# Hybrid decoder layer on eight cores: one tile's residual, the second half of the row statistics, and two loads of the sample slot in other places of a written-out order

## The chip, the cores and the metric

The kernel runs on one Trainium2 chip, on all 8 cores at once. Each core works on its own 2 prompt sequences and 16 sample sequences; the cores exchange nothing. The metric is the device time in microseconds of the slowest core; lower is better.

## What is computed

Each token's row x (1024 values) is modulated, projected, mixed in two head groups, projected back and normalized:

```python
h = x * (1.0 + scale) + shift
z = h @ w_in          # q_a, k_a, v_a, g_a (window attention), q_r, k_r, v_r, g_r (retention)
# A: window attention of 8 heads with sinks, times silu(g_a)
# B: retention in chunks of 128 with a carried state S, rotation of q_r and k_r, group norm, times silu(g_r)
y = mixed @ w_out
r = DEEPNORM_ALPHA * x + gate * y
rn = (r - mean(r)) * rsqrt(var(r) + LN_EPS)
out = rn * ln_w + ln_b
```

The sample tokens (8 per sequence) do the same against a cached window and a cached retention state of 4 x 128 x 128 per sequence, which is read, updated and written back.

## The kernel before

A core has 33 units of 128 rows: 16 tiles of the first sequence (u = 0 to 15), the sample rows (u = 16, `SM`), and 16 tiles of the second sequence (u = 17 to 32). Units 0 to 3 (`EARLY = 4`) go through a start-up program of their own; from there one unit takes one slot. Nothing is scheduled by a tool: `pe_program`, `act_program`, `dve_program`, `pool_program` and `sp_program` each write out one engine's order, and engines meet only in semaphores. A wait that is not met holds everything that stands behind it on its engine, and SP's and POOL's DMA issues stand in such an order too.

What a slot u does on each engine:

- PE: scores of retention (`score_matrix`, L454), the state product, attention scores; the projections of unit u+1 (`project`, L365); retention; `out_projection` of unit u-1 (L431); `attend` (L497, L500); in some slots one, two or three pieces of a transposed q/k projection for a later group of four tiles (`project_T`, L386).
- DVE: mask of the retention scores (`retention_weights`, tile `Pr`, L1245), gates (`silu_gates`, L1141), the cap of the current block's exponentials (`limit_prompt("c")`, L1231), state update (L1309), group statistics, rotation of unit u+1 (L1127 to L1135), the cap of the previous block's exponentials (L1231 again), then for unit u-1 the gated output (`gate_out`, L1180, L1182), after `attention_finish` of unit u the `residual` (L1189), and `row_stats`: two `bn_stats` (L1195), `bn_aggr` (L1199), variance plus epsilon into `vpl` (L1203), minus the mean into `ngm` (L1206).
- POOL: the power -1/2 of the group variance (L1490), `weigh_rows` and `bias_rows` (the row times ln_w, plus ln_b, L1469 and L1474), the sum of the rotation (L1496), keys times decay (L1513), and last `row_rstd` (L1484), the power -1/2 of `vpl` into `rsl`. In the sample slot it also runs `spread_values` (L1518).
- ACT: the tanh of the gates, the exponentials, copies out of PSUM, and `scale_out` (L886, L888), which normalizes the row of unit u-2 from `ngm` and `rsl`; in some slots `modulate` (L829), which makes the modulated input of a later group of tiles.
- SP: loads of x rows (`load_x`, L1619), of tables, of x transposed; the transposing copy `turn_mixed` (L1654); `store_y` (L1629). In the sample slot a loop of 16 steps stores a state (L1736) and loads another (`load_state`, L1661) into a ring of nine buffers: load k+9 waits until store k has landed.

The order of the sample slot's state work on the other engines follows the loads: ACT copies each state to bf16 (L1055), PE multiplies with it (L760) and makes its update (L767), DVE adds the update (L1445), SP stores it. `x` of a tile sits in one of two buffers `xt`, so `load_x(u)` waits until `residual(u-2)` has read the buffer (`v_lnr`).

Of the kernel before, what the change touches and what calls it, by code (L numbers as in the profile page):

```python
# [11 lines left out]
AF = mybir.ActivationFunctionType  # L12
# [64 lines left out]
def build_program():  # L77
# [115 lines left out]
    vpl = scr[:, 74:75]  # L193
    rsl = scr[:, 75:76]
    ngm = scr[:, 76:77]
    shl = scr[:, 77:78]
# [61 lines left out]
    HSLOT = {0: [(1, 0, 2), (1, 2, 4), (1, 4, 6), (1, 6, 8)], 4: [(2, 0, 4), (2, 4, 8)], 7: [(3, 0, 4)], 8: [(3, 4, 8)], 15: [(5, 0, 5), (5, 5, 8)], 18: [(6, 0, 5), (6, 5, 8)],  # L258
# [558 lines left out]
    def act_program(e):  # L817
# [184 lines left out]
        for u in range(U + 2):  # L1002
# [7 lines left out]
            elif live and u != SM:  # L1010
                n = UNITS[u][1]
                e.wait_ge(t_Sc, prompts(u))
                e.activation(out=Eb[:, 0, :], in_=banks(4), func=AF.Exp, scale=0.125).then_inc(a_Ec, 1)
                if EARLY < u < U - 1:
                    scale_out(u - 3 if u <= EARLY + 2 else u - 2)
# [14 lines left out]
                parts = HSLOT.get(u, [])  # L1030
# [44 lines left out]
    def dve_program(e):  # L1075
# [121 lines left out]
        def row_moments(u):  # L1197
            after_steps()
            step(e.bn_aggr(mv_ln, st_ln))  # L1199
            after_steps()  # L1200
            if u > 0:
                e.wait_ge(p_rsl, u)
            e.tensor_scalar(vpl, mv_ln[:, 1:2], LN_EPS, None, ALU.add).then_inc(v_vpl, 1)  # L1203
            if u > 0:
                e.wait_ge(a_shl, u)
            e.tensor_scalar(ngm, mv_ln[:, 0:1], -1.0, None, ALU.mult).then_inc(v_lnc, 1)  # L1206

        def row_stats(u):
            row_sums(u)
            row_moments(u)  # L1210
# [36 lines left out]
        def finish_last(u):  # L1247
            o = o_rows(u)
            e.wait_ge(d_x[u % 2], 16 * (u // 2 + 1))
            e.wait_ge(d_y[u % 2], y_before(u))  # L1250
            for nh in range(2):
                c = slice(nh * 512, (nh + 1) * 512)
                e.wait_ge(t_y, at(u) + nh)
                step(e.tensor_tensor(o[:, c], bank(nh), gbc[:, c], ALU.mult))
                after_steps()
                step(e.scalar_tensor_tensor(o[:, c], xt[:, u % 2, c], ALPHA, o[:, c], ALU.mult, ALU.add))
                after_steps()
                step(e.bn_stats(st_ln[:, nh * 6:(nh + 1) * 6], o[:, c]))
            after_steps()
            step(e.bn_aggr(mv_ln, st_ln))  # L1260
            after_steps()
            e.wait_ge(p_rsl, u)
            e.tensor_scalar(vpl, mv_ln[:, 1:2], LN_EPS, None, ALU.add).then_inc(v_vpl, 1)
            step(e.scalar_tensor_tensor(o, o, mv_ln[:, 0:1], lnw_bc[:], ALU.subtract, ALU.mult))
            after_steps()
            e.wait_ge(p_rsl, at(u))
            for nh in range(2):
                c = slice(nh * 512, (nh + 1) * 512)
                e.scalar_tensor_tensor(o[:, c], o[:, c], rsl, lnb_bc[:, c], ALU.mult, ALU.add).then_inc(v_last, 1)
# [103 lines left out]
        def enter_slots():  # L1373
# [7 lines left out]
            residual(2)  # L1381

        for u in range(U + 2):
# [6 lines left out]
            elif live and u != SM:  # L1390
                n = UNITS[u][1]
                retention_weights(u)
                silu_gates(u)
                e.wait_ge(a_Ec, prompts(u))
                limit_prompt("c")
                if u == U - 1:
                    row_moments(u - 2)
# [65 lines left out]
    def pool_program(e):  # L1463
# [75 lines left out]
        for u in range(U + 2):  # L1539
# [5 lines left out]
            elif u == EARLY - 1:  # L1545
# [55 lines left out]
    def sp_program(e):  # L1601
# [95 lines left out]
        for u in range(EARLY, U + 2):  # L1697
# [15 lines left out]
            elif u == EARLY:  # L1713
                load_x(4)
# [14 lines left out]
            if u == SM:  # L1729
                for it in range(16):  # L1730
                    if it == 6:
                        load_x(u + 1)
                    if it >= 8:
                        load_sample_gate(it - 8)
# [159 lines left out]
```

## Time and profile before

| | |
|---|---|
| time, median of 3 runs | 677.02 us (676.47 to 679.18) |
| time of the profiled execution | 675.6 us |
| its span, core 0 (slowest) | 673.2 us (other cores 669.7 to 672.8) |
| busy: PE, DVE, ACT, POOL | 88%, 77%, 51%, 51% of the span |
| chain that ended last, by engine | PE 66%, DVE 16%, DMA 8%, issue 6% |

The span runs from the first to the last instruction; 2.4 us of the profiled time lie around it. The chain is followed back from the last instruction, at each step to what released it, so its shares say on whose work the end hung. In the rows further down a time is in us from the span's start, PE is TensorE, DVE VectorE, ACT ScalarE, POOL GpSimd, SPq the DMA issues of SyncE; `L` is the line, then the operation, output tile, input tiles, shapes, and in brackets how long the engine had been idle and what ended that. PEclk is the granted TensorE clock as a share of full speed.

### The profile page before, as it was taken

To read this page: it belongs to the slowest core of one execution; us is meant where nothing else is said; L and a number is where in the kernel's file an instruction comes from. 1 tells how busy PE (TensorE), PEld (TensorE's weight loads), DVE (VectorE), ACT (ScalarE), POOL (GpSimd) and SP (SyncE) were. 2 spreads that over 40 slices of the span, in tenths; PEclk is the share of its full clock that TensorE was granted. 3 is DMA by queue.
4 is the path that set the end of the run, shared out by engine and by line. 5 is a ranking of instruction groups with operands and counts; after the bars stand their busy time and mean duration, and the time that the engine had idled before them with its cause. 6 is when DMAs were issued, how large, how long until landed. Compare 5 with 4: busy or idle time off the path is not lost.

```text
span 672.6 us, 14033 instructions; the slowest of 8 cores (669.7 to 673.2 us)
## 1 busy us (share of the span) xinstructions
PE 594.9 (88%) x4107; PEld 302.8 (45%) x4180; DVE 515.1 (77%) x1428; ACT 341.9 (51%) x559; POOL 341.8 (51%) x228
## 2 busy tenths in 40 slices
PE   0048999999999999999999899999999999999971
PEld 0024454444444445544454454454544554555440
DVE  1012888598889878899987489886978898789997
ACT  0023258356546745545585357566545665455540
POOL 4010442266376676655683056644654565456674
PEclk9999999999999999999999799999999999999996
DMA  8999999781764349327648856832633322222232
GB/s 142 206 184 178 219 188 221 198 268 49 171 188 126 93 122 146 81 82 223 181 102 258 284 157 126 227 100 73 210 103 101 88 86 88 87 87 87 80 87 110
DMA packets 68546, 97.68 MB, mean 145 GB/s; under 512 B 44056, under 2 KB 50392, under 8 KB 66040
## 3 DMA queue, kind: packets, MB, share of 16 engines
q1 hardware_dynamic: 61480, 81.58, 42.6%
q0 software_dynamic: 6992, 15.21, 14.7%
q8 instruction: 35, 0.57, 0.3%
q14 instruction: 39, 0.32, 0.2%
HBM read 79.99 MB, written 24.38 MB: 155 GB/s over the span
## 4 chain that ended last, share of the span: by engine, by line
PE 66%; DVE 16%; DMA 8%; issue 6%; ACT 1%; POOL 1%; DVEq 1%; another core or an unknown queue 0%; POOLq 0%; SPq 0%; ACTq 0%
PE ps L365 31%; PE ps L431 11%; PE ps L386 9%; DMA cch<-wada 5%; PE ps L408 4%; PE ps L464 2%; PE ps L416 2%; DVE rA L1127 2%; DVE Sst L1309 1%; DVE rc L1165 1%; DVE scr L1146 1%; PE ps L497 1%; DVE Eb L1231 1%; DVE mixed L1226 1%; DVE ot L1189 1%
## 5 line engine op out<-in xcount | busy, mean ns | idle before, releaser
L1490 POOL TENSOR_TENSOR scr<-scr,smalls_s 128x4 f32<-128x4 f32 x33 | 33.8, 1023 | 166.9 <-DVE scr L1156 157.1
L431 PE MATMUL ps<-wog,mixT 128*128 128x512 bf16 x509 | 115.4, 379 | 0.8 <-DVE sg L1141 0.7
L1474 POOL TENSOR_TENSOR ot<-ot,lnb_bc 128x1024 f32<-128x1024 f32 x30 | 71.2, 2374 | 38.8 <-DVE ot L1189 38.0
L1496 POOL TENSOR_TENSOR qkr<-rA,rB 128x1024 bf16<-128x1024 f32 x29 | 74.4, 2565 | 16.8 <-DVE rB L1135 13.1
L431 PEld LDWEIGHTS ps<-wog,mixT 128*128 128x128 bf16 x512 | 49.8, 98 | 60.6 <-issue 1.1
L1469 POOL TENSOR_TENSOR ot<-ot,lnw_bc 128x1024 f32<-128x1024 f32 x30 | 71.1, 2371 | 4.3 <-DVE sld L1189 2.3
L365 PE MATMUL ps<-wsb_vr,hT 128*128 128x512 bf16 x229 | 56.5, 389 | 1.2 <-DVE Sst L1309 1.0
L365 PE MATMUL ps<-wsb_gr,hT 128*128 128x512 bf16 x230 | 54.5, 379 | 0.2
L386 PE MATMUL ps<-hT,wsb_q 128*128 128x512 bf16 x213 | 51.3, 386 | 3.5 <-DVE hT L1291 3.0
L867 ACT COPY qkrT<-ps 128x1024 bf16<-128x1024 bf16 x33 | 33.4, 1013 | 40.8 <-PE ps L416 40.8
L365 PE MATMUL ps<-wsb_qr,hT 128*128 128x512 bf16 x218 | 51.9, 380 | 2.2 <-issue 2.1
L365 PE MATMUL ps<-wsb_ga,hT 128*128 128x512 bf16 x218 | 52.1, 379 | 1.3 <-issue 0.8
L365 PE MATMUL ps<-wsb_kr,hT 128*128 128x512 bf16 x221 | 52.6, 379 | 0.6
L872 ACT ACTIVATE tg<-ps 128x1024 f32<-128x1024 f32 x29 | 29.6, 1020 | 42.9 <-PE ps L365 42.9
L1226 DVE SCALAR_TENSOR_TENSOR mixed<-ps,scr,sg 128x64 bf16<-128x64 f32 x232 | 47.2, 276 | 5.3 <-DVE scr L1221 5.2
L1231 DVE TENSOR_TENSOR Eb<-Eb,lims_s 128x1024 bf16<-128x1024 bf16 x64 | 48.5, 759 | 1.4 <-ACT Eb L935 0.8
L1018 ACT ACTIVATE Eb<-ps 128x1024 bf16<-128x1024 f32 x27 | 27.6, 1024 | 36.4 <-PE ps L464 36.4
L1245 DVE TENSOR_TENSOR Pr<-ps,maskR_s 128x512 bf16<-128x512 f32 x33 | 22.8, 691 | 29.8 <-PE ps L454 29.8
L844 ACT CAST qaT<-ps 128x512 bf16<-128x512 f32 x32 | 18.7, 583 | 50.9 <-PE ps L386 46.8
L829 ACT ACTIVATE hT<-xT_s,condT 128x512 bf16<-128x512 f32 x56 | 41.1, 803 | 0.0
L1195 DVE BATCH_NORM_STATS2 scr<-ot 128x6 f32<-128x512 f32 x60 | 38.6, 685 | 2.9
L880 ACT ACTIVATE mixed<-rc,scr 128x128 bf16<-128x128 f32 x116 | 37.1, 392 | 5.5 <-POOL scr L1490 4.1
(205 smaller groups left out, 1192.5 us busy)
## 6 DMA issues: line engine op xcount, KB each, us to landing
xT_s<-xT SPq DMA_DIRECT2D x8, 2048.0 KB, 12.0
xt<-xp SPq DMA_DIRECT2D x32, 512.0 KB, 4.7
yp<-ot SPq DMA_DIRECT2D x29, 512.0 KB, 3.0
tabt<-tabs SPq DMA_DIRECT2D x29, 128.0 KB, 4.6
wog<-wada POOLq DMA_DIRECT2D x3, 1024.0 KB, 23.3
sld<-wada POOLq DMA_DIRECT2D x2, 1024.0 KB, 42.4
sld<-srT SPq DMA_DIRECT2D x8, 256.0 KB, 6.4
xT_s<-srT SPq DMA_DIRECT2D x8, 256.0 KB, 6.3
```

What stands on the lines that cost most here:

```text
L365: ins = e.matmul(bank(bk, 0, w), h_src(u, kc), wsb[key][:, kc, :], start=kc == 0, stop=kc == 7)
L386: ins = e.matmul(bank(bk), wt, hTg[g % 2][:, kc, :], start=kc == 0, stop=kc == 7)
L431: ins = e.matmul(bank(bk + nh), mixT[:, u % 2, kc, :], wog[:, kc, nh * 512:(nh + 1) * 512], start=kc == 0, stop=kc == 7)
L829: ins = e.activation(out=hTg[g % 2][:, kc, :], in_=xTg[:, kc, :], func=AF.Identity, bias=condT[:, kc, b:b + 1], scale=condT[:, 8 + kc, b:b ...
L880: ins = e.activation(out=mix(u)[:, 512 + h * 128:640 + h * 128], in_=rc[:, h, :], func=AF.Copy, scale=rstd[:, h:h + 1])
L1195: step(e.bn_stats(st_ln[:, k * 6:(k + 1) * 6], o[:, k * 512:(k + 1) * 512]))
L1226: ins = e.scalar_tensor_tensor(mix(u)[:, hd * 64:hd * 64 + 64], view[:, hd // 4, hd % 4, 0:64], rden[:, hd:hd + 1], sg[:, u % 4, hd * 64:h ...
L1231: e.tensor_tensor(view, view, lim3.broadcast_to(shape), ALU.min).then_inc(done, 1)
L1469: e.tensor_tensor(o, o, lnw_bc[:], ALU.mult).then_inc(p_lnw, 1)
L1474: e.tensor_tensor(o, o, lnb_bc[:], ALU.add).then_inc(p_yout, 1)
L1490: e.tensor_tensor(rstd, vpe, smalls[:, 16:20], ALU.pow).then_inc(p_rstd, 1)
L1496: e.tensor_tensor(qkr(u).rearrange("p h d -> p (h d)"), rA[:], rB[:], ALU.add).then_inc(p_qk, 1)
```

## The change

There are four parts. The row scalars (`vpl`, `rsl`, `ngm`, `shl`) lie in two places, by the parity of the unit, and their waits reach back one unit further. The `bn_aggr` and the two small operations of unit u-1 leave the end of slot u; the aggregate stands behind the next slot's `Pr`, the two others behind that slot's gates. The residual of tile 2 goes from ahead of slot 4 to its end, and with it `load_x(4)`, while ACT's second half of a `modulate` goes from slot 4 to slot 5. In the sample slot SP issues `load_x(17)` and the eight rows of the sample gate (L1647) behind the last state load.

```diff
-    vpl = scr[:, 74:75]
-    rsl = scr[:, 75:76]
-    ngm = scr[:, 76:77]
-    shl = scr[:, 77:78]
+    vpl = [scr[:, 78:79], scr[:, 79:80]]
+    rsl = [scr[:, 80:81], scr[:, 81:82]]
+    ngm = [scr[:, 82:83], scr[:, 83:84]]
+    shl = [scr[:, 84:85], scr[:, 85:86]]
...
-    HSLOT = {0: [...], 4: [(2, 0, 4), (2, 4, 8)], 7: [(3, 0, 4)], ...
+    HSLOT = {0: [...], 4: [(2, 0, 4)], 5: [(2, 4, 8)], 7: [(3, 0, 4)], ...
...
                 e.activation(out=Eb[:, 0, :], in_=banks(4), func=AF.Exp, scale=0.125).then_inc(a_Ec, 1)
+                if u == EARLY + 1:
+                    modulate(*HSLOT[u][0])
                 if EARLY < u < U - 1:
                     scale_out(u - 3 if u <= EARLY + 2 else u - 2)
...
-        def row_moments(u):
+        def row_aggregate(u):
             after_steps()
             step(e.bn_aggr(mv_ln, st_ln))
+
+        def row_shift(u):
             after_steps()
-            if u > 0:
-                e.wait_ge(p_rsl, u)
-            e.tensor_scalar(vpl, mv_ln[:, 1:2], LN_EPS, None, ALU.add).then_inc(v_vpl, 1)
-            if u > 0:
-                e.wait_ge(a_shl, u)
-            e.tensor_scalar(ngm, mv_ln[:, 0:1], -1.0, None, ALU.mult).then_inc(v_lnc, 1)
+            if u > 1:
+                e.wait_ge(p_rsl, u - 1)
+            e.tensor_scalar(vpl[u % 2], mv_ln[:, 1:2], LN_EPS, None, ALU.add).then_inc(v_vpl, 1)
+            if u > 1:
+                e.wait_ge(a_shl, u - 1)
+            e.tensor_scalar(ngm[u % 2], mv_ln[:, 0:1], -1.0, None, ALU.mult).then_inc(v_lnc, 1)
...
                 retention_weights(u)
+                if u > EARLY + 1 and u != SM + 1:
+                    row_aggregate(u - 2)
                 silu_gates(u)
+                if u > EARLY + 1 and u != SM + 1:
+                    row_shift(u - 2)
...
                     if u == EARLY:
-                        row_stats(2)
+                        back_rows(2)          # residual(2), then row_stats(2)
                     else:
                         if u == EARLY + 1:
                             residual(3)
                             row_stats(3)
                         residual(u - 1)
-                        if u == U - 2:
-                            row_sums(u - 1)
-                        else:
-                            row_stats(u - 1)
+                        row_sums(u - 1)
...
# POOL, slots 3 to 5
-                e.wait_ge(v_lnr, EARLY - 1)
+                e.wait_ge(v_lnr, EARLY - 2)
                 affine_bias(0)
...
-                if u > EARLY:
-                    e.wait_ge(v_lnr, u)
-                bias_rows(u - 3)
-                row_rstd(u - 2)
+                if u == EARLY:
+                    e.wait_ge(v_lnr, EARLY - 1)
+                    bias_rows(u - 3)
+                    row_rstd(u - 2)
+                else:
+                    row_rstd(u - 2)
+                    e.wait_ge(v_lnr, u)
+                    bias_rows(u - 3)
```

Three places as the order of instructions shows them. First DVE from the end of slot 12 to the start of slot 13 (slots without a transposed projection). The scr rows are the small statistics, Pr the mask of slot 13, sg its gates, Eb its first cap. Before:

```order
L1189 SCALAR_TENSOR_TENSOR ot<-xt,ot 128x1024 [waits v_gy0,v_gy,d_x0]
L1195 BN_STATS scr<-ot 128x6 [waits v_lnr]
L1195 BN_STATS scr<-ot 128x6
L1199 BN_AGGR scr<-scr 128x2 [waits v_step]
L1203 TENSOR_SCALAR scr<-scr 128x1 [waits v_step,p_rsl]
L1206 TENSOR_SCALAR scr<-scr 128x1 [waits a_shl]
L1245 TENSOR_TENSOR Pr<-ps,maskR_s 128x512 [waits t_sc]
L1141 SCALAR_TENSOR_TENSOR sg<-tg,ps 128x1024 [waits a_tg,v_mixA,v_gc]
L1231 TENSOR_TENSOR Eb<-Eb,lims_s 128x1024 [waits a_Ec]
```

The same stretch of DVE in the changed kernel:

```order
L1191 SCALAR_TENSOR_TENSOR ot<-xt,ot 128x1024 [waits v_gy0,v_gy,d_x0]
L1197 BN_STATS scr<-ot 128x6 [waits v_lnr]
L1197 BN_STATS scr<-ot 128x6
L1250 TENSOR_TENSOR Pr<-ps,maskR_s 128x512 [waits t_sc]
L1201 BN_AGGR scr<-scr 128x2 [waits v_step]
L1143 SCALAR_TENSOR_TENSOR sg<-tg,ps 128x1024 [waits a_tg,v_mixA,v_gc]
L1207 TENSOR_SCALAR scr<-scr 128x1 [waits v_step,p_rsl]
L1210 TENSOR_SCALAR scr<-scr 128x1 [waits a_shl]
L1236 TENSOR_TENSOR Eb<-Eb,lims_s 128x1024 [waits a_Ec]
```

Nothing stands between the last `bn_stats` and `Pr` any more; the three small operations are now two pieces, and the second one is ahead of the cap.

Second, SP in slot 4: x of tile 4 (first `xt<-xp`), stores of tiles 0 and 1 (`yp<-ot`), `turn_mixed(4)`, x of tile 5. Before:

```order
L1619 DMA xt<-xp 128x1024 [waits v_lnr]
L1629 DMA yp<-ot 128x1024 [waits p_yout]
L1654 DMA_TRANSPOSE mixT<-mixed 128x8x128 [waits v_mixA,a_mixR,t_y]
L1629 DMA yp<-ot 128x1024 [waits p_yout]
L1619 DMA xt<-xp 128x1024 [waits v_lnr]
```

The changed kernel:

```order
L1642 DMA yp<-ot 128x1024 [waits p_yout]
L1667 DMA_TRANSPOSE mixT<-mixed 128x8x128 [waits v_mixA,a_mixR,t_y]
L1642 DMA yp<-ot 128x1024 [waits p_yout]
L1632 DMA xt<-xp 128x1024 [waits v_lnr] x2
L1637 DMA tabt<-tabs 128x256 [waits v_rot]
```

The load of tile 4's x moved past three issues to the end of the slot.

Third, SP in the sample slot, steps 5 to 8 of the ring. srs is the state output, srT its input, sld and xT_s hold the nine buffers. Before:

```order
L1661 DMA sld<-srT 128x512 [waits d_so3]
L1619 DMA xt<-xp 128x1024 [waits v_lnr]
L1736 DMA srs<-xT_s 128x512 [waits v_Snw]
L1661 DMA xT_s<-srT 128x512 [waits d_so4]
L1736 DMA srs<-xT_s 128x512 [waits v_Snw]
L1661 DMA xT_s<-srT 128x512 [waits d_so5]
L1647 DMA gbc<-gS 16x1024 [waits v_gy0,v_gy]
L1736 DMA srs<-xT_s 128x512 [waits v_Snw]
L1661 DMA xT_s<-srT 128x512 [waits d_so6]
```

The changed kernel:

```order
L1674 DMA sld<-srT 128x512 [waits d_so3]
L1745 DMA srs<-xT_s 128x512 [waits v_Snw]
L1674 DMA xT_s<-srT 128x512 [waits d_so4]
L1745 DMA srs<-xT_s 128x512 [waits v_Snw]
L1674 DMA xT_s<-srT 128x512 [waits d_so5]
L1745 DMA srs<-xT_s 128x512 [waits v_Snw]
L1674 DMA xT_s<-srT 128x512 [waits d_so6]
L1745 DMA srs<-sld 128x512 [waits v_Snw]
L1632 DMA xt<-xp 128x1024 [waits v_lnr]
```

The ring of stores and loads is unbroken until its last load, and x of tile 17 stands behind it. POOL's order at this place is the same in both kernels: `row_rstd(14)`, then `spread_values`, `weigh_rows(14)` and `bias_rows(14)`, for which SP's `store_y(14)` waits ahead of the ring's first store.

## Rows read from the trace of the kernel before

**Rows 1.** View of stages, core 0: bounds, length, each engine's busy us; slots and groups.

```profile
137.30:211.99 74.69, 70.34 (x468) 34.88 (x474) 64.33 (x175) 44.44 (x72) 49.05 (x28) 1.00 0.56 151
211.99:227.21 15.22, 15.01 (x110) 7.86 (x110) 13.20 (x38) 10.76 (x18) 7.75 (x7) 1.00 0.26 79
227.21:246.55 19.34, 18.99 (x126) 9.23 (x126) 16.24 (x47) 9.78 (x16) 13.51 (x11) 1.00 0.47 129
282.16:328.88 46.72, 45.73 (x322) 23.25 (x325) 43.78 (x123) 24.12 (x40) 27.72 (x19) 1.00 0.57 158
403.31:438.26 34.95, 34.15 (x231) 17.02 (x233) 30.63 (x89) 23.13 (x37) 22.22 (x14) 1.00 0.74 176
474.19:563.03 88.84, 87.87 (x590) 44.57 (x598) 75.00 (x215) 49.99 (x81) 51.90 (x32) 1.00 0.41 116
563.03:581.70 18.67, 18.46 (x126) 9.42 (x126) 14.72 (x42) 9.02 (x16) 9.83 (x6) 1.00 0.27 79
613.86:644.98 31.12, 30.55 (x216) 15.58 (x218) 29.21 (x85) 16.20 (x27) 19.67 (x13) 1.00 0.31 90
```

**Rows 2.** Timeline of DVE, from slot 12 into slot 13: start, duration.

```profile
297.12 1.29 DVE L1195 BATCH_NORM_STATS2 scr<-ot 128x6 f32<-128x512 f32 x2
298.51 0.21 DVE L1199 BATCH_NORM_AGGREGATE scr<-scr 128x2 f32<-128x12 f32 x1
298.90 0.15 DVE L1203 TENSOR_SCALAR scr<-scr 128x1 f32<-128x1 f32 x1 [0.17 <-DVE scr L1199]
...
299.11 0.69 DVE L1245 TENSOR_TENSOR Pr<-ps,maskR_s 128x512 bf16<-128x512 f32 x1
```

**Rows 3.** Waits of PE over the span: us in total, times, longest.

```profile
PE ps L497 <- DVE Eb L1231: 4.1, 11, 1.5
```

**Rows 4.** Timeline, slot 3 into slot 4, three engines.

```profile
137.93 1.23 DVE L1189 SCALAR_TENSOR_TENSOR sld<-xt,sld 128x1024 f32<-128x1024 f32 x1 [0.17 <-DVE sld L1182]
...
139.42 2.36 POOL L1469 TENSOR_TENSOR ot<-ot,lnw_bc 128x1024 f32<-128x1024 f32 x1 [2.24 <-DVE sld L1189]
139.78 1.00 ACT L1013 ACTIVATE Eb<-ps 128x1024 bf16<-128x1024 f32 x1
140.88 1.44 DVE L1231 TENSOR_TENSOR Eb<-Eb,lims_s 128x1024 bf16<-128x1024 bf16 x1
```

**Rows 5.** Timeline, slots 4 to 6: late gates, the scalars' wait, PE's wait.

```profile
152.93 2.93 ACT L829 ACTIVATE hT<-xT_s,condT 128x512 bf16<-128x512 f32 x4
...
176.51 0.15 DVE L1203 TENSOR_SCALAR scr<-scr 128x1 f32<-128x1 f32 x1 [1.48 <-POOL scr L1484]
...
177.95 0.22 PE L695 MATMUL ps<-Sbf,qkrT 128*128 128x128 bf16 x1 [1.31 <-DVE Pr L1245]
```

**Rows 6.** Timeline, slot 7: a DVE cap and the two POOL operations beside it.

```profile
195.76 2.35 POOL L1474 TENSOR_TENSOR ot<-ot,lnb_bc 128x1024 f32<-128x1024 f32 x1
...
196.77 1.89 DVE L1231 TENSOR_TENSOR Eb<-Eb,lims_s 128x1024 bf16<-128x1024 bf16 x1
...
198.06 1.00 POOL L1484 TENSOR_TENSOR scr<-scr,smalls_s 128x1 f32<-128x1 f32 x1
```

**Rows 7.** Sample slot, core 0: timeline of POOL, DVE, SP, PE; its stage.

```profile
346.75 0.56 POOL L1484 TENSOR_TENSOR scr<-scr,smalls_s 128x1 f32<-128x1 f32 x1
347.26 3.61 POOL L1518 TENSOR_TENSOR xT_s<-vr_r,smalls_s 128x2048 bf16<-128x2048 bf16 x1
...
349.45 1.96 DVE L1231 TENSOR_TENSOR Eb<-Eb,lims_s 128x1024 bf16<-128x1024 bf16 x1 [0.19 <-ACT Eb L1046]
...
356.22 0.34 SPq L1629 DMA_DIRECT2D yp<-ot  x1
...
376.25 0.24 PE L760 MATMUL ps<-qkrT,xT_s 128*128 128x8 bf16 x4 [2.72 <-ACT xT_s L1055]
...
346.88:388.44 41.56, 36.70 (x277) 18.44 (x281) 25.89 (x54) 20.28 (x36) 13.57 (x8) 0.92 0.80 256
```

**Rows 8.** View of stages, core 2, twelve us of the sample slot.

```profile
370.00:382.00 12.00, 12.00 (x59) 5.61 (x58) 5.86 (x16) 5.04 (x8) 0.00 (x0) 0.50 0.92 317
```

More of the change, by code:

```diff
@@ L885, in scale_out @@
             e.wait_ge(p_rsl, at(u))
-            e.activation(out=shl, in_=ngm, func=AF.Copy, scale=rsl).then_inc(a_shl, 1)
+            e.activation(out=shl[u % 2], in_=ngm[u % 2], func=AF.Copy, scale=rsl[u % 2]).then_inc(a_shl, 1)
             e.wait_ge(a_shl, at(u))
-            e.activation(out=o_rows(u), in_=o_rows(u), func=AF.Identity, bias=shl, scale=rsl).then_inc(a_on, 1)
+            e.activation(out=o_rows(u), in_=o_rows(u), func=AF.Identity, bias=shl[u % 2], scale=rsl[u % 2]).then_inc(a_on, 1)
         def fold_group_weight(k):
@@ L1029, in act_program @@
                     scale_out(u - 2)
-                parts = HSLOT.get(u, [])
+                parts = [] if u == EARLY + 1 else HSLOT.get(u, [])
                 for g, k0, k1 in parts[:1]:
@@ L1261, in finish_last @@
             after_steps()
-            e.wait_ge(p_rsl, u)
-            e.tensor_scalar(vpl, mv_ln[:, 1:2], LN_EPS, None, ALU.add).then_inc(v_vpl, 1)
+            e.wait_ge(p_rsl, u - 1)
+            e.tensor_scalar(vpl[u % 2], mv_ln[:, 1:2], LN_EPS, None, ALU.add).then_inc(v_vpl, 1)
             step(e.scalar_tensor_tensor(o, o, mv_ln[:, 0:1], lnw_bc[:], ALU.subtract, ALU.mult))
@@ L1268, in finish_last @@
                 c = slice(nh * 512, (nh + 1) * 512)
[L1269 removed]
+                e.scalar_tensor_tensor(o[:, c], o[:, c], rsl[u % 2], lnb_bc[:, c], ALU.mult, ALU.add).then_inc(v_last, 1)
         e.wait_ge(a_ct, 1)
@@ L1291, in dve_program, with back_rows @@
             e.tensor_scalar(hTg[0][:, kc, :], xTg[:, kc, :], condT[:, 8 + kc, 0:1], condT[:, kc, 0:1], ALU.mult, ALU.add).then_inc(v_m0, 1)
+        def back_rows(u):
+            residual(u)
+            row_stats(u)
         def back(u):
             gate_out(u)
-            residual(u)
-            row_stats(u)
+            back_rows(u)
         def update_state(u):
@@ L1380, in enter_slots @@
             gate_out(2)
-            residual(2)
         for u in range(U + 2):
@@ L1481, in row_rstd @@
             e.wait_ge(v_vpl, at(u))
-            if u > 0:
-                e.wait_ge(a_on, u)
-            e.tensor_tensor(rsl, vpl, smalls[:, 16:17], ALU.pow).then_inc(p_rsl, 1)
+            if u > 1:
+                e.wait_ge(a_on, u - 1)
+            e.tensor_tensor(rsl[u % 2], vpl[u % 2], smalls[:, 16:17], ALU.pow).then_inc(p_rsl, 1)
         def group_rstd(u):
@@ L1713, in sp_program @@
             elif u == EARLY:
-                load_x(4)
                 store_y(0)
@@ L1723, in sp_program @@
                 store_y(1)
+                load_x(4)
             elif u == EARLY + 1:
@@ L1730, in sp_program @@
                 for it in range(16):
[L1731 to L1734, printed above, removed]
                     e.wait_ge(v_Snw, it + 1)
@@ L1738, in sp_program @@
                         load_state(it - 2 + NSL)
+                    if it == 2 + 16 - NSL:
+                        load_x(u + 1)
+                    if it >= 3 + 16 - NSL:
+                        load_sample_gate(it - 3 - 16 + NSL)
+                for j in range(13 - (16 - NSL), 8):
+                    load_sample_gate(j)
                 for k in range(NSL):
```

8 lines of the change are left out of this document (5 added, 3 removed).

## The prediction

> **What bounds the kernel now.** I read the chain that ended last first: PE carries two thirds of it, DVE a sixth. Then I cut the span at the start of each slot's retention scores and compared slots of one kind in the view of stages [rows 1]. Slot 8 has no transposed projection and takes 15.22 us; slot 26 is the stage of 18.67 us and has two, so one costs 1.73 us. Both are solid matmul work (15.01 and 18.46 us busy), and I take 15.22 + 1.73 n as the length of a slot in which PE waits for nobody. Against this floor the reader is to see excess in four kinds of place:
>
> - slots 4 to 7: 74.69 us (16.64, 19.93, 20.65 and 17.47 by the same cuts), where 4 x 15.22 + 5 x 1.73 = 69.5 would do;
> - slots 12 to 14: 46.72 against 45.66; slots 18 and 19: 34.95 against 33.9; slots 30 and 31: 31.12 against 30.44; slot 9: 19.34 against 18.67; slots 22 to 26, with seven projections: 88.84 against 88.2. Slot 15 has another mix and no floor of its own; I count it like slot 14. Together 4.1 us without slot 15, 4.6 with it;
> - the sample slot: 41.56 us with 36.70 us of PE busy, part of it at a lower clock;
> - the end, slot 32 and after, where DVE leads.
>
> In the second kind DVE is the slower engine. From the timeline of DVE, slot 13's Pr started at 299.11, in line behind the row statistics of unit 11, and PE paid for DVE's lag at `attend`: 4.1 us in 11 waits for the cap of the previous block [rows 3].
>
> **Row scalars behind Pr: minus 4.2 us, and minus 0.25 at the end.** In slot 12 the two `bn_stats` started at 297.12 and were over at 298.41; `bn_aggr` started at 298.51, `vpl` at 298.90, and Pr at 299.11 [rows 2]. An operation that waits for nothing starts some 0.08 us before the end of its forerunner, so Pr could start at 298.33: 0.78 us sooner. Most of these 0.78 us are latency: each waits for the one ahead, while the aggregate takes 0.21 us and a small one 0.15. Behind Pr and behind the gates their inputs are long there. I price them at the start-to-start steps of the same rows, 0.13 for the aggregate and 0.21 for the pair, 0.34 in all. DVE's round falls by 0.78 - 0.34 = 0.44 us. Its lag over PE comes only in slots in which DVE is slower than 15.22 us: three slots in a row took 46.72, 15.57 each, and 15.57 - 0.44 = 15.13 lies just under the floor. So PE leads everywhere and a slot gains 0.44 us or its whole excess, whichever is less: slot 9 0.44, slots 12 to 14 1.06, slot 15 0.44, slots 18 and 19 0.88, slots 22 to 26 0.66, slots 30 and 31 0.68, sum 4.2. In slot 32 the same operations stand in DVE's leading chain between a cap and the group statistics and save two of the three latencies, 0.25 us. The bounds: if the gain is only the latencies of 0.17 us that the rows show, twice per slot in 10 slots, 3.4 us less the overlap, near 2.5; if all excess goes, 4.9.
>
> What pays for it: the cap of the current block and all behind it start 0.34 us later in slots where DVE did not lag. There `vr` of the next unit waits for the state, and this wait had slack; the `attend` waits fall with the lag. `scale_out` of ACT hangs on the power of `vpl`, which moves from ahead of the slot to behind the gates, 1.9 us later than Pr; ACT's second exponential stands behind it. I price that at nothing: the row's scaling ends about where the previous-block scores are ready, and ACT idles later in the slot. Without this cover it would be up to 1 us in each slot with a lag.
>
> The power may also meet the cap of DVE. In slot 7 it took 1.00 us beside a cap that had itself taken 1.89 us beside `bias_rows` [rows 6], against 0.56 us at 346.75 [rows 7]. So such a meeting costs the power 0.44 us. This is ACT's and POOL's time, not PE's. By the Trainium skill (SBUF — State Buffer, the part on the port pair that VectorE and GpSimd share) the pair is an exclusive lock for whole instructions, and a VectorE operation with two SBUF inputs takes it too; rows 6 agree, and by that rule `residual(2)` would in its new place stand off against `decay_keys`, at most its whole length.
>
> **Slots 4 to 7: minus 2.5 us.**
> - Slot 4 loses 0.3. `residual(2)` of 1.23 us leaves the front, but the cap there started at 140.88 when ACT's exponential (139.78, 1.00 us) was done, so it does not start earlier. It took 1.44 us because `weigh_rows(0)` ran until 141.78 [rows 4]. That operation no longer waits for `residual(2)` and starts near 137.2, so that `bias_rows(0)` of 2.35 us now lies over the cap, until about 142.05: 0.27 us worse, and PE's two waits of slot 4 grow by it. 16.64 becomes 16.9.
> - Slot 5 gains 1.0. Its tanh waited for the second `modulate`, which ran from 152.93 to 155.86 [rows 5]; now that stands behind an exponential. `residual(2)` and its statistics end 1.3 us later than the statistics did, so Pr of slot 5 starts near 155.8, still in time for PE, and the gates at 156.4 instead of 157.0. Of the slot's 1.26 us over the floor (two projections) a quarter of a us is left: 19.93 becomes 18.9.
> - Slot 6 gains 1.8. At 176.51 DVE had waited 1.48 us for POOL's power of tile 3, since there was one place for it, and PE 1.31 us for Pr behind [rows 5]. With two places and with tile 4's scalars moved on, Pr starts 1.1 us after the slot's start instead of 3.1. 20.65 becomes 18.9.
> - Slot 7 stays at 17.47: its cap meets POOL's `bias_rows(4)` [rows 6], and the added 0.34 us goes into that wait.
>
> Sum 72.2 against 74.69. Bounds: 1.3 us if `residual(2)` at the end of slot 4 waits out half a POOL operation of 2.35 us and shifts slot 5, 3.8 us if the waits all go. `load_x(4)` now waits until about 156.5; it is read near 171.
>
> **The sample slot: no change, between minus 3 and plus 1.5 us.** For the move itself: 0.5 MB of x of tile 17 stood in the queue ahead of the last state loads; at the stage's 256 GB/s that is 2.0 us, and PE waited 2.72 us at 376.25 for the state of step 13 [rows 7]. The stage's mean clock of 0.92 is the level 0.5 (1.2 GHz) for some 6.6 of its 41.56 us, after that idle time. Against it: `row_rstd(14)` stands in POOL's order ahead of `spread_values`. Its input `vpl` came ahead of the slot (power at 346.75, `spread_values` at 347.26); now it comes behind the gates, just ahead of the cap at 349.45, and the power would end near 350.7. `spread_values` starts 3.4 us later, then come `weigh_rows(14)`, `bias_rows(14)`, and SP's `store_y(14)`, which went out at 356.22, goes out near 359.6. The first state store stands behind it in SP's order, and load 9 waits for that store. So the ring starts 2.5 to 3 us later, and what the missing x load gives is spent. PE would idle from step 9 on rather than at step 13, and its clock would fall earlier: in core 2 it lay at 0.50 for 12 us on end [rows 8], and its span of 672.8 us is about as long. I expect step 15 within 1 us of where it was.
>
> **The sum.** 2.5 + 4.2 + 0.25 + 0 = 6.95 us. The profiled time of 675.6 becomes 668.65; the median shown is 1.4 us above it, so 677.02 becomes 670.1 us.
>
> **The rivals.**
> 1. *The ring is not delayed, or the clock holds* (0.20). For it: x of tile 17 is out of the way, and the 6.6 us at half clock cost 3.3. Against it: the order on POOL and SP. 3 to 4 us more: 666.6 us.
> 2. *DVE's round gives half* (0.20). The moved operations cost their full latency or ACT's second exponential is late in lagging slots: 2.1 us instead of 4.2, and slots 4 to 7 give 1.5: 673.2 us.
> 3. *Sample slot longer* (0.08): the ring's delay in full (3 us) and a low clock over the last projections: 673 to 676 us.
> 4. *The other side, slower than before* (0.04). The same late store of tile 14, with the ring at its worst: if load 9 lands 8 us later than now and every step follows at 1.9 us, the slot grows by 9 us against 6.95 gained: 679 us. It decides from the point where step 15 on PE comes 7 us after the old one. Against it: nine buffers, of which four are loaded long before.
>
> The forecast itself holds 0.48, with a range of its own of 668 to 672 us.
>
> **How the numbers follow.** What a measurement of this kernel can tell from no change is 0.5%, 3.4 us, so faster begins under 673.6 us. The forecast, rival 1 and over half of rival 2 lie under it: 0.82. Same: the rest of rival 2 and most of rival 3, 0.14. Slower: 0.04. The range of 666.0 to 674.0 us takes in rival 1 and nearly all of rival 2.
>
> **What would show it.** In the changed profile: Pr directly behind the second `bn_stats` with at most 0.1 us between; slots 13, 14 and 30 near 15.2 us; slots 5 and 6 near 18.9; no wait of DVE for the power in slot 6; the sample slot near 41.5 us with `spread_values` 3.4 us later and the store of tile 14 about 12.7 us after the slot's start instead of 9.3. I would be wrong if POOL's delay doesn't reach the ring, if the clock holds at 1.0 there, or if PE waits for ACT in slots where it did not.

## The result

The changed kernel takes 675.06 us (median of 18 runs); the kernel before, run beside it, 677.69 (18 runs). The ratio is 0.9962, interval 0.9953 to 0.997: 2.6 us faster, a real gain, but under the half per cent that I had set as the bound, and 5 us from the forecast of 670.1. In one of the 18 runs of each kernel (714.36 and 770.71 us) the cores of one die ran at a lower clock; the ratios, and the medians from here on, leave such runs out. The profiled execution took 674.07 us; its slowest core is core 1 (before, core 0).

The page of the profile after, spans, shares and the chain that ended last:

```profile
span 672.5 us, 14104 instructions; the slowest of 8 cores (664.5 to 672.5 us)
...
PE 600.3 (89%) x4180; PEld 304.5 (45%) x4180; DVE 513.5 (76%) x1428; ACT 340.7 (51%) x559; POOL 348.8 (52%) x228
...
PE 77%; DMA 9%; DVE 6%; issue 3%; POOL 2%; ACT 2%; POOLq 0%; DVEq 0%; another core or an unknown queue 0%; SPq 0%; ACTq 0%
```

The page doesn't say where the time went. The busy shares are those of before within a point. In the chain PE has 77% for 66% and DVE 6% for 16%, and nothing there points to a slot. The view of stages does, cut at the start of each slot's retention scores as in [rows 1]. Core 1, after; the order is slots 4 to 7, 9, **10**, 12 to 14, the sample slot, 18 and 19, 22 to 26, 30 and 31, and from slot 32 to the end:

```profile
139.26:210.94 71.68, 70.42 (x476) 35.07 (x473) 62.73 (x172) 44.09 (x72) 49.66 (x28) 1.00 0.57 154
...
226.16:244.83 18.67, 18.67 (x127) 9.44 (x125) 15.20 (x44) 9.48 (x16) 12.22 (x7) 1.00 0.45 131
244.83:268.84 24.01, 20.40 (x128) 10.04 (x125) 20.72 (x43) 9.23 (x16) 14.31 (x12) 0.93 0.92 127
...
285.78:331.69 45.91, 45.91 (x327) 23.53 (x325) 43.47 (x126) 23.64 (x40) 28.81 (x19) 1.00 0.51 161
349.14:389.91 40.77, 36.05 (x283) 18.07 (x281) 26.43 (x57) 20.36 (x36) 13.75 (x8) 0.96 0.81 259
404.94:439.51 34.57, 34.20 (x235) 17.16 (x233) 29.65 (x86) 22.81 (x37) 22.23 (x13) 1.00 0.70 180
475.44:563.59 88.15, 88.15 (x599) 44.80 (x597) 73.09 (x212) 49.80 (x81) 53.11 (x31) 1.00 0.41 117
614.46:644.89 30.43, 30.43 (x220) 15.72 (x217) 28.65 (x85) 15.83 (x27) 20.37 (x13) 1.00 0.31 92
...
644.89:672.50 27.61, 10.52 (x79) 4.99 (x76) 22.70 (x55) 8.58 (x15) 15.84 (x9) 0.80 0.35 117
```

Read each against its row of before: -3.01, -0.67, then **+5.34 in slot 10** (18.67 before, by the same cuts), -0.81, -0.79, -0.38, -0.69, -0.69, and -0.58 at the end (28.19 before). Slot 15 gave 0.55 more (18.00 to 17.45). This sets core 1 against core 0, which is harmless where all cores agree within a few hundredths, but not in the sample slot: there core 1 alone went from 40.28 to 40.77, and the mean of the eight cores from 40.70 to 39.99, which is -0.71. Slot 4 began 1.96 us later in this core; its start lies anywhere from 135.6 to 142.2 us over the cores of all profiles of this study, and whether the change has a part in that I can't tell. So all that was forecast came, in sum even a little more, and one slot that the prediction never looked at took 5 us back. It did so on all eight cores: slot 10 is 24.95, 24.01, 24.13, 22.44, 24.12, 22.43, 24.13 and 24.10 us on cores 0 to 7.

**What happened in slot 10.** POOL's program has, at the end of slot 9 and behind `row_rstd(8)`, a block for the cached keys and values: a memset of `va1c` and five DMA issues (the rows show the tile as `cch`, of which `va1c` is a part). Before, timeline of POOL, core 0 (slot 10 began at 246.55), and last DVE's cap of the previous block's exponentials:

```profile
245.06 0.55 POOL L1484 TENSOR_TENSOR scr<-scr,smalls_s 128x1 f32<-128x1 f32 x1
245.56 0.25 POOL L1594 MEMSET cch<- 128x32 bf16 x1
...
246.37 3.53 POOL L1598 DMA_DIRECT2D cch<-cvN  x4
252.08 1.04 POOL L1490 TENSOR_TENSOR scr<-scr,smalls_s 128x4 f32<-128x4 f32 x1 [2.19 <-DVE scr L1156]
253.10 2.35 POOL L1469 TENSOR_TENSOR ot<-ot,lnw_bc 128x1024 f32<-128x1024 f32 x1
255.96 2.55 POOL L1496 TENSOR_TENSOR qkr<-rA,rB 128x1024 bf16<-128x1024 f32 x1 [0.51 <-DVE rB L1135]
...
255.61 0.68 DVE L1231 TENSOR_TENSOR Eb<-Eb,lims_s 128x1024 bf16<-128x1024 bf16 x1
```

After, core 1 (slot 10 began at 244.83), POOL, then DVE's previous-block cap and PE's `attend`:

```profile
247.49 0.86 POOL L1493 TENSOR_TENSOR scr<-scr,smalls_s 128x1 f32<-128x1 f32 x1 [4.12 <-DVE scr L1207]
248.30 0.24 POOL L1607 MEMSET cch<- 128x32 bf16 x1
...
249.10 3.53 POOL L1611 DMA_DIRECT2D cch<-cvN  x4
252.61 1.07 POOL L1499 TENSOR_TENSOR scr<-scr,smalls_s 128x4 f32<-128x4 f32 x1
253.63 2.36 POOL L1478 TENSOR_TENSOR ot<-ot,lnw_bc 128x1024 f32<-128x1024 f32 x1
255.95 2.33 POOL L1505 TENSOR_TENSOR qkr<-rA,rB 128x1024 bf16<-128x1024 f32 x1
...
254.09 4.75 DVE L1236 TENSOR_TENSOR Eb<-Eb,lims_s 128x1024 bf16<-128x1024 bf16 x1
...
258.99 0.21 PE L497 MATMUL ps<-va,Eb 128*128 128x65 bf16 x1 [3.61 <-DVE Eb L1236]
```

The power now waits 4.12 us for `vpl`, which DVE writes behind slot 10's gates. The block behind it ends at +7.8 us of the slot instead of having POOL idle at +3.3, and the group power is 2.25 us later in the slot (+7.78 for +5.53). From there POOL has no gap: `weigh_rows(8)` and `rotate_add(11)` run back to back. Before, `weigh_rows` was over 0.16 us ahead of the cap, and the cap (0.68 us) started ahead of `rotate_add`, which had waited 0.51 us for `rB`: it began inside neither. Now it starts 0.46 us after the start of `weigh_rows`, and ends 0.56 us after the end of the *second* POOL operation: 4.75 us for 0.68 us of work. PE waits 3.61 us for it. The rest is the clock, in the view of stages of slot 10, cut at that wait:

```profile
244.83:255.38 10.55, 10.55 (x63) 4.82 (x60) 9.40 (x27) 6.52 (x12) 7.80 (x9) 1.00 0.91 171
255.38:258.99 3.61, 0.00 (x2) 0.03 (x1) 3.61 (x2) 0.00 (x0) 3.40 (x3) 0.98 1.89 120
258.99:262.77 3.78, 3.78 (x25) 1.94 (x26) 3.34 (x13) 0.00 (x0) 0.75 (x1) 0.57 0.05 3
```

After 3.61 us without a matmul the granted clock is 0.57 for 3.78 us, near the lower of its two levels (1.2 GHz), and 1.73 of the 5.34 us are lost there. The timelines of PE of core 0 (the first two rows) and core 3 show both cases; the wait is the same and the projection behind it is not:

```profile
255.62 0.22 PE L497 MATMUL ps<-va,Eb 128*128 128x65 bf16 x1 [3.61 <-DVE Eb L1236]
256.47 3.60 PE L386 MATMUL ps<-hT,wsb_q 128*128 128x512 bf16 x8
...
255.86 0.19 PE L497 MATMUL ps<-va,Eb 128*128 128x65 bf16 x1 [3.61 <-DVE Eb L1236]
256.34 1.89 PE L386 MATMUL ps<-hT,wsb_q 128*128 128x512 bf16 x8
```

Core 0 has a slot 10 of 24.95 us, core 3 one of 22.44.

### The profile page after: what moved, and what is told of

Read it like the earlier page. It is cut to its first block, busy times and chain, and to the rows that moved or that the text cites. A ratio compares the mean times of both kernels' runs of the same rounds, so it can differ in the third digit from the quotient of the medians.

```text
span 672.5 us, 14104 instructions; the slowest of 8 cores (664.5 to 672.5 us)
## 1 busy us (share of the span) xinstructions
PE 600.3 (89%) x4180; PEld 304.5 (45%) x4180; DVE 513.5 (76%) x1428; ACT 340.7 (51%) x559; POOL 348.8 (52%) x228
## 4 chain that ended last, share of the span: by engine, by line
PE 77%; DMA 9%; DVE 6%; issue 3%; POOL 2%; ACT 2%; POOLq 0%; DVEq 0%; another core or an unknown queue 0%; SPq 0%; ACTq 0%
PE ps L365 37%; PE ps L431 14%; PE ps L386 10%; DMA wsb_q<-w_q 6%; PE ps L408 4%; PE ps L464 3%; PE ps L416 2%; PE ps L497 1%; DVE Eb L1236 1%; DMA srs<-sld 1%; PE ps L500 1%; PE ps L454 1%; DMA xT_s<-srT 1%; PE ps L677 1%; PE ps L696 1%
## 5 line engine op out<-in xcount | busy, mean ns | idle before, releaser
L1493 POOL TENSOR_TENSOR scr<-scr,smalls_s 128x1 f32<-128x1 f32 x33 | 28.4, 861 | 77.2 <-DVE scr L1207 77.2
L386 PE MATMUL ps<-hT,wsb_q 128*128 128x512 bf16 x224 | 56.4, 401 | 2.0 <-DMA wsb_q<-w_q 2.0
L365 PE MATMUL ps<-wsb_qr,hT 128*128 128x512 bf16 x232 | 55.1, 380 | 0.0
L365 PE MATMUL ps<-wsb_kr,hT 128*128 128x512 bf16 x232 | 54.8, 379 | 0.0
L365 PE MATMUL ps<-wsb_ga,hT 128*128 128x512 bf16 x232 | 54.8, 379 | 0.0
L1236 DVE TENSOR_TENSOR Eb<-Eb,lims_s 128x1024 bf16<-128x1024 bf16 x64 | 52.6, 822 | 2.2 <-ACT Eb L1013 1.2
## 6 DMA issues: line engine op xcount, KB each, us to landing
xT_s<-xT SPq DMA_DIRECT2D x8, 2048.0 KB, 12.1
```

Source lines behind the costliest of these rows:

```text
L365: ins = e.matmul(bank(bk, 0, w), h_src(u, kc), wsb[key][:, kc, :], start=kc == 0, stop=kc == 7)
L386: ins = e.matmul(bank(bk), wt, hTg[g % 2][:, kc, :], start=kc == 0, stop=kc == 7)
L1236: e.tensor_tensor(view, view, lim3.broadcast_to(shape), ALU.min).then_inc(done, 1)
```

## The experiments

Theory L: the late block, and through it the lock over two operations. The rivals were D (the cached keys' transfers or SyncE's new order disturb slot 10), W (the gains were oversized and slot 10 merely hides it), and, within L, G (POOL's lateness costs by itself and the lock is a side effect). Times stand beside the kernel before on the same chip: 677.51 us in the first four experiments, 677.42 in the second four.

**1. The block ahead of `row_rstd(8)`.**

```diff
                 bias_rows(u - 2)
+                if u == 9:
+                    for k in range(2):
+                        e.wait_ge(d_mt[k], turned(EARLY - 2 + k))
+                    e.memset(va1c[:, :, :, 64:65], 2.0).then_inc(p_ones, 1)
+                    e.dma_start(out=kTc, in_=ckT).then_inc(d_kc, 16)
...
                 row_rstd(u - 1)
             elif u == U:
                 affine_bias(u - 2)
                 row_rstd(u - 1)
-            if u == 9:
-                for k in range(2):
-                    e.wait_ge(d_mt[k], turned(EARLY - 2 + k))
...
```

> The changed kernel, with GpSimd's block for the cached keys and values (the memset of va1c and five DMA issues) put ahead of row_rstd(8) in slot 9 instead of behind it. Theory L (late block, then lock): the change's row_rstd(8) now waits for the variance that VectorE writes in slot 10, the block behind it ends 2.3 us later in the slot, weigh_rows and rotate_add run without a gap, and VectorE's second mask of slot 10, started inside the first, waits for both. With the block ahead, slot 10 goes from 24.0 back to 18.7 us on every core and the time falls by 5.3 us, to about 669.8 beside 675.1. Rival D (the sixteen-queue transfers of the cached keys themselves, or the new order of SyncE, disturb slot 10): the transfers still fall there or beside it, slot 10 stays above 22 us and the time stays within 1 us of the changed kernel's. Rival W (the forecast gains were too large, slot 10's loss only hides it): slot 10 returns but the time stays above 672.

Measured: 670.45 us, ratio 0.9893 (0.9877 to 0.991). Slot 10 is 18.67 on all cores. POOL in slots 9 and 10, and the cap (core 3, slot 10 from 244.32):

```profile
242.80 0.24 POOL L1603 MEMSET cch<- 128x32 bf16 x1
...
243.61 3.53 POOL L1607 DMA_DIRECT2D cch<-cvN  x4
247.12 0.73 POOL L1493 TENSOR_TENSOR scr<-scr,smalls_s 128x1 f32<-128x1 f32 x1
250.05 1.02 POOL L1499 TENSOR_TENSOR scr<-scr,smalls_s 128x4 f32<-128x4 f32 x1 [2.20 <-DVE scr L1158]
...
253.93 2.55 POOL L1505 TENSOR_TENSOR qkr<-rA,rB 128x1024 bf16<-128x1024 f32 x1 [0.53 <-DVE rB L1137]
...
253.58 0.68 DVE L1236 TENSOR_TENSOR Eb<-Eb,lims_s 128x1024 bf16<-128x1024 bf16 x1
```

The 0.53 us gap ahead of `rotate_add` is back, and so is the cap of 0.68 us, which starts 0.17 us after `weigh_rows` (251.05 to 253.41) has ended. D and W fall: the same six instructions now end 2.8 us into slot 10 and not 7.8, their transfers fall in the same stretch, and the time is the forecast within 0.4 us.

**2. The kernel before, with its block held back.**

```diff
                 for k in range(2):
                     e.wait_ge(d_mt[k], turned(EARLY - 2 + k))
+                e.wait_ge(v_sg, at(10))
                 e.memset(va1c[:, :, :, 64:65], 2.0).then_inc(p_ones, 1)
```

> The kernel before, with one wait added on GpSimd: the block for the cached keys starts only when VectorE has written slot 10's gates (2.5 us into the slot), about where the change puts it. Nothing else of the change is in it. Theory L: the kernel before gets the same slot 10, 22 to 25 us instead of 18.67, GpSimd's weigh_rows and rotate_add back to back, VectorE's second mask held over 4 us, and the time is 682 to 683 (677.3 and 5.3). Rivals D and W, and any that put the loss down to the row scalars in two places or to VectorE's new order: slot 10 stays at 18.7 to 19.2 and the time within 0.6 us of 677.3.

Measured: 681.6 us, ratio 1.006 (1.0042 to 1.0078), 4.1 us slower. Slot 10 is 21.73 us on six cores and 23.4 on two; no other slot but the scattering sample slot moves by more than 0.1 us on most cores. Timeline of its slowest core: the pair on POOL, the cap, PE:

```profile
255.11 2.38 POOL L1469 TENSOR_TENSOR ot<-ot,lnw_bc 128x1024 f32<-128x1024 f32 x1
257.43 2.35 POOL L1496 TENSOR_TENSOR qkr<-rA,rB 128x1024 bf16<-128x1024 f32 x1
...
256.11 4.23 DVE L1231 TENSOR_TENSOR Eb<-Eb,lims_s 128x1024 bf16<-128x1024 bf16 x1
...
260.49 0.19 PE L497 MATMUL ps<-va,Eb 128*128 128x65 bf16 x1 [2.90 <-DVE Eb L1231]
```

One wait in the old kernel makes the loss, with nothing of the change in it. The slot is shorter than my 22 to 25 us on six cores, and the time just under my 682 to 683: the cap took 4.23 us, not 4.75, and only two cores paid the clock as well. The slots lie in two heaps, 21.73 and 23.4, 1.7 us apart, as in the changed kernel (22.43 and 24.1).

**3. The block late, `weigh_rows(8)` out of the pair.**

```diff
                 group_rstd(u)
-                weigh_rows(u - 2)
+                if u != 10:
+                    weigh_rows(u - 2)
                 if nxt:
                     rotate_add(u + 1)
                     decay_keys(u + 1)
+                    if u == 10:
+                        weigh_rows(u - 2)
```

> The changed kernel with its late block left where it is; in slot 10 alone GpSimd does weigh_rows(8) behind rotate_add and decay_keys instead of ahead of them. The block is as late as in the changed kernel (group_rstd at +7.8 us of the slot), so only the pile of weigh_rows and rotate_add on the shared port is gone. Theory L in its narrow form (it is the lock over two operations in a row): VectorE's second mask takes about 0.7 us or at most waits out one operation, slot 10 is 18.7 to 20.5 us, and the time 670 to 671.5. Rival G (the late group_rstd and the late rotate_add cost by themselves, the lock is an effect beside): slot 10 stays at 22 us or more and the time at 673.5 to 675.

Measured: 670.83 us, ratio 0.9907 (0.989 to 0.9924); slot 10 is 18.67 us, and slot 11 pays 0.67 (17.61 for 16.94). POOL and the cap:

```profile
251.31 1.07 POOL L1499 TENSOR_TENSOR scr<-scr,smalls_s 128x4 f32<-128x4 f32 x1
253.14 2.55 POOL L1505 TENSOR_TENSOR qkr<-rA,rB 128x1024 bf16<-128x1024 f32 x1 [0.75 <-DVE rB L1137]
...
252.79 0.68 DVE L1236 TENSOR_TENSOR Eb<-Eb,lims_s 128x1024 bf16<-128x1024 bf16 x1
```

This decides between L and G. The group power is as late as in the changed kernel, and costs nothing. What costs is that the cap starts inside `weigh_rows` with `rotate_add` directly behind; with `weigh_rows` gone from there, the cap meets no POOL operation at its start. No run keeps `weigh_rows` over the cap and parts the pair, so how much of the 3.6 us is the first operation and how much the second rests on the timeline: the cap ended 2.85 us after the end of the first of the two.

**4. The row scalars alone, with the block ahead.** Tile 2's residual, its modulation and SyncE's order are as in the kernel before (the first and the last group of hunks of the diff undone).

> Of the change only the row scalars in two places and the row aggregate in the next slot, with the cached-keys block ahead of row_rstd(8); slots 4 and 5 (tile 2's residual, its modulation, load order) and SyncE's order in the sample slot are as in the kernel before. Forecast from the profile of the changed kernel: slots 4 to 7 as before (74.7 us), slots 9, 12 to 15, 18, 19, 22 to 26, 30 and 31 give 4.0 us, slot 10 nothing: 673.0 to 673.6 (677.3 less 4.0). If the sample slot is longer for row_rstd(14) and its store coming 2.8 us later, with nothing given back by SyncE's order, up to 1.5 more: 674.5. If the gain of those slots were an accident of phases (they lie 3 us earlier in the changed kernel), the time would be above 675.

Measured: 673.5 us, ratio 0.9944 (0.9925 to 0.9963). Slots 9, 12 to 15, 18, 19, 22 to 26, 30 and 31 are as short as in the full change, so that gain belongs to this part. Slots 4 to 7 were not as before, against my expectation: 16.52, 19.94, **18.67**, 17.25. Slot 6's 2.0 us and slot 7's 0.2 need the second place for the scalars alone, and of the part on slots 4 and 5 only slot 5's 0.93 us is left, less 0.24 that slot 4 pays. The sample slot, 42.85 us on the mean of the cores, was the longest so far, which led to the second four.

**5 to 8. The sample slot**, all with the block ahead. Tile 14's row statistics whole in slot 15 again:

```diff
                         residual(u - 1)
-                        row_sums(u - 1)
+                        if u == SM - 1:
+                            row_stats(u - 1)
+                        else:
+                            row_sums(u - 1)
             elif live:
                 retention_weights(u)
-                row_aggregate(u - 2)
                 silu_gates(u)
-                row_shift(u - 2)
```

> The version with the cached-keys block ahead (670.4 us beside 677.5), and tile 14's row statistics whole in slot 15, as in the kernel before, so that GpSimd is free for spread_values at the start of the sample slot and y of tile 14 is stored some 2.8 us earlier in it; SyncE keeps the change's order. Slot 15 gives back its 0.55 us (17.45 to 18.00). Theory R (my step on the sample slot: the late row_rstd(14) delays the ring of sample states): the sample slot falls from a mean of 41.6 to about 39.8 us and the time to 669.0. Rival N (the sample slot's length is set by the granted clock and by chance, not by that delay): it stays at 41 to 42 and the time rises by the 0.55 to 671.0.

Measured: 670.31 us, ratio 0.9892 (0.9875 to 0.9909).

SyncE's hunk in the sample slot undone:

```diff
                 for it in range(16):
+                    if it == 6:
+                        load_x(u + 1)
+                    if it >= 8:
+                        load_sample_gate(it - 8)
                     e.wait_ge(v_Snw, it + 1)
...
-                    if it == 2 + 16 - NSL:
-                        load_x(u + 1)
-                    if it >= 3 + 16 - NSL:
-                        load_sample_gate(it - 3 - 16 + NSL)
-                for j in range(13 - (16 - NSL), 8):
-                    load_sample_gate(j)
```

> The version with the block ahead, with SyncE's order in the sample slot as in the kernel before (x of tile 17 at the seventh sample, gate rows from the ninth), all else of the change kept. If SyncE's new order is worth what the two versions of the first four runs suggest (sample slot 41.6 with it, 42.9 without), the mean sample slot is 42.9 us and the time 671.7. If that difference was scatter of single profiles, the slot is 41 to 42 and the time 670.5 within 0.6.

Measured: 672.45 us, ratio 0.9925 (0.9907 to 0.9943).

Both of these edits together:

> The version with the block ahead, with tile 14's row statistics whole in slot 15 and SyncE's order in the sample slot as before: the sample slot is that of the kernel before in every order. Expected: slot 15 18.00 us, sample slot as in the two profiles with that order (40.7 and 41.6 us), so 41.2, and a time of 670.6. With the runs of the three others it gives what row_rstd(14) costs under either order of SyncE: theory R says 1.5 to 2 us under each, rival N nothing under either.

Measured: 670.6 us, ratio 0.9897 (0.9883 to 0.991).

`row_rstd(14)` behind `spread_values` on GpSimd:

```diff
             elif u == SM:
                 spread_values()
+                row_rstd(u - 2)
                 affine_bias(u - 2)
...
-                row_rstd(u - 1)
+                if u != SM - 1:
+                    row_rstd(u - 1)
```

> The version with the block ahead, with row_rstd(14) moved behind spread_values on GpSimd, so that spread_values does not wait 3 us for the variance in the sample slot. Slot 15 keeps 17.45 us. spread_values would start at about 0.5 us of the slot instead of 3.9, and the store of tile 14 come 1 us earlier, not 2.8. Theory R: a third of the delay is gone, the sample slot falls by 0.6 us to 41.0, the time to 669.8. Rival N: no difference, 670.4. A loss is open too: VectorE's mask of the sample slot at 1 to 3 us could now wait under spread_values; then the slot grows by up to 2 us and the time to 672.

Measured: 670.15 us, ratio 0.9885 (0.9872 to 0.9899).

Length of the sample slot, mean over the eight cores of the profiled execution, in us:

| | tile 14's scalars whole in slot 15 | in the sample slot |
|---|---|---|
| SyncE's order of before | 40.70 (kernel before), 41.62 (run 2), 41.52 (run 7) | 42.85 (run 4), 42.57 (run 6) |
| SyncE's order of the change | 40.01 (run 5) | 39.99 (after), 41.59 (run 1), 41.68 (run 3) |
| the same, `spread_values` first | | 40.44 (run 8) |

Under the old order of SyncE the two cells don't overlap: the late power costs 1.4 us, and the times agree (run 7 against run 6: 0.9897 and 0.9925, 1.9 us). Under the new order the means differ by 1.1 us, but one profile of three with the late power is as short as the one without, and the times of runs 1 and 5 are the same (0.9893, 0.9892): there I can't show it. SyncE's order with the late power is worth 1.6 us by the slots and about 2 by the times (run 6 against run 1); with the early power 1.3 by the slots, and nothing that the times can tell (runs 7 and 5). So neither R nor N of the expectations holds under both orders. Run 8 had its slot and its time near R's figures (40.44 for 41.0 us, 670.15 for 669.8), but by the time it can't be told from run 1, where nothing of it was done. Slot 15 gave back nothing in runs 5 and 7 (17.45 us, where I expected 18.00); that the slots ahead of it no longer lag and so leave DVE room there is my guess.

The delay is in the traces. In the changed kernel, sample slot from 349.14; POOL, then SP's store of tile 14 and the first state load that waits for a buffer:

```profile
351.86 0.94 POOL L1493 TENSOR_TENSOR scr<-scr,smalls_s 128x1 f32<-128x1 f32 x1 [2.95 <-DVE scr L1207]
352.77 3.60 POOL L1527 TENSOR_TENSOR xT_s<-vr_r,smalls_s 128x2048 bf16<-128x2048 bf16 x1
...
361.25 0.34 SPq L1642 DMA_DIRECT2D yp<-ot  x1
361.69 2.32 SPq L1745 DMA_DIRECT2D srs<-sld  x3
365.77 0.34 SPq L1674 DMA_DIRECT2D sld<-srT  x1
```

The store goes out at +12.1 us of the slot, for +9.3 in [rows 7]. What comes of that differs from core to core, by the granted clock: in this kernel's sample slot the means are 0.96, 0.96, 0.92, 1.00, 0.92, 1.00, 0.96 and 1.00. The view of stages, core 5:

```profile
346.24:383.87 37.63, 34.24 (x283) 17.46 (x281) 26.35 (x57) 20.26 (x36) 13.74 (x8) 1.00 0.85 281
```

Cores 3, 5 and 7 held the upper level and took 37.5, 37.6 and 39.0 us; the others 40.8 to 41.6.

## Why the prediction missed

**The step that failed** is the part "What pays for it" under the row scalars. It followed the power of `vpl` to the engine that waits for its result (ACT, priced at nothing, and rightly so) and to the cap that might meet it (0.44 us), but not to what stands behind it in POOL's own order. Where the input of an instruction comes later by a slot's boundary and 4 us, everything queued behind that instruction moves too. In the usual slots nothing stands behind it but the next group power, which is not due before that. In slot 9 there was the cached-keys block, 4.3 us. For the sample slot I did this very step, and found `spread_values` behind `row_rstd(14)`; I did not go through the other slots for it. The missing term is +5.3 us on the profiled core (3.6 of wait, 1.7 of clock), 3.8 to 6.3 over the cores; runs 1, 2 and 3 show it by taking it out, by putting it in alone, and by taking `weigh_rows` out of the cap's way. No rival of mine held it: the four were about the sample slot and DVE's round.

The other steps:

- **Row scalars behind Pr, -4.2.** Came, in sum. DVE from slot 12 into 13 after the change, for [rows 2]:

```profile
300.81 1.29 DVE L1197 BATCH_NORM_STATS2 scr<-ot 128x6 f32<-128x512 f32 x2
302.01 0.67 DVE L1250 TENSOR_TENSOR Pr<-ps,maskR_s 128x512 bf16<-128x512 f32 x1
302.60 0.20 DVE L1201 BATCH_NORM_AGGREGATE scr<-scr 128x2 f32<-128x12 f32 x1
302.72 1.17 DVE L1143 SCALAR_TENSOR_TENSOR sg<-tg,ps 128x1024 bf16<-128x1024 f32 x1
```

  Pr starts 1.20 us after the start of the pair of `bn_stats`, where it was 1.99, and the aggregate pushes the gates by 0.12, as priced. Slots 9, 12 to 15, 18, 19, 22 to 26, 30 and 31 gave 0.67, 0.81, 0.55, 0.38, 0.69 and 0.69, 3.8 us in sum. Single ones were off both ways, and that the sum is within 0.4 is in part luck: slots 18 and 19 gave 0.38 of 0.88, slots 12 to 14 0.81 of 1.06, slot 9 0.67 where I had 0.44. Slot 19 went from 19.24 to 19.35, and PE still waits 0.37 us there for the cap (0.30 before), so PE doesn't lead everywhere, as I had it. PE's waits at `attend`, 4.1 us in 11 in [rows 3], are now 5 with 5.1 us, and without slot 10's 3.6 us 4 with 1.5:

```profile
PE ps L497 <- DVE Eb L1236: 5.1, 5, 3.6
```

- **Slots 4 to 7, -2.5.** -3.01; slots 5 and 6 measured 19.01 and 18.67 where I had 18.9 and 18.9, slot 7 17.26 where I had no gain. In slot 4 the cap lasted 1.53 us beside `bias_rows(0)`, and the part cost 0.24 us (run 4 against run 1), for the 0.3 forecast; against the kernel before the slot is only 0.1 longer.

- **The sample slot, 0 between -3 and +1.5.** -0.7 on the mean of the cores. Both halves of the step have their sign, but not under every order: the late power costs 1.4 with SyncE's old order, and SyncE's new order gives 1.6 with the late power. `spread_values` started 3.25 us later in the slot (3.4 forecast), the store 2.8 (3.4).
- **The end, -0.25.** -0.58 on the profiled cores. On the mean of the cores the end takes 28.13 and 28.09 us in the two kernels without the moved scalars (before, run 2) and 27.63 to 27.73 in the eight with them, so about 0.45, nearly twice the term.
- **The lock.** By the Trainium skill (SBUF — State Buffer, "Who interferes with whom") the port pair that VectorE and GpSimd share is an exclusive lock for whole instructions. The trace agrees for one operation: in rows 6 the cap ended 0.55 us after the POOL operation that it had started in. In slot 10 it shows more than I took from the rule: I used one operation's length, and the two POOL operations back to back held the cap over both, 4.75 us for 0.68.

With the block ahead, the changed kernel runs at 670.45 us, the forecast within 0.4. It and the versions of runs 5, 7 and 8 (670.15 to 670.6) beat both kernels by over 4 us and can't be told from each other.

## What to carry to other kernels

When a wait is moved later, list on the engine that waits every instruction queued behind it, in every iteration and not only in a typical one: the one-off blocks (loads for a later phase, a memset) are where a free move turns dear. Then look whether the lateness lays one of them, or two without a gap, over the moment when an engine that shares a resource with them starts its own operation. Put one-off DMA issues ahead of an instruction that waits, not behind it.

## What the runs showed of the hardware

- A DVE operation of 0.68 us that begins inside a POOL operation can be held over the next one too. In slot 10 the next one (128x1024, 2.3 us) followed without a gap, and the cap took 4.75 us (changed kernel) and 4.23 us (run 2), on all eight cores. It is not so each time. In slot 4 of the kernel before, the next one began 0.15 us after the end of the first; the cap, begun inside the first, went ahead [rows 4], and the POOL operation was the longer one:

```profile
141.93 2.61 POOL L1474 TENSOR_TENSOR ot<-ot,lnb_bc 128x1024 f32<-128x1024 f32 x1
```

  In slot 7 POOL's power of 128x1 followed without a gap, and the cap ended 0.55 us after the first operation [rows 6]. Whether the gap or the kind of the second operation decides, no run separates.
- The price of a stall of PE had two parts. After 3.61 us without a matmul, six of eight cores ran the next matmuls at the lower level (eight of 128x512 in 3.60 us in place of 1.89 on core 0) and lost 1.6 to 2.5 us more; two did not. After 2.90 us it was two of eight. Why one core loses it and the next does not stays open.
- The issue of five software DMAs on POOL took 0.64 us (one) and 3.52 to 3.54 us (four) of that engine in all ten profiles, wherever in slots 9 and 10 the block stood.
